# A transformer block on one core: routing picks moved from the end of a step into the next step's attention heads

## The chip, the cores and the metric

One core of a Trainium2 chip (trn2). The metric is the device time of one launch in microseconds, the median of the runs. Engines: TensorE (PE), VectorE (DVE), ScalarE (ACT), GpSimd (POOL) and SyncE (SP, here only DMA issues).

## The reference

A diffusion backbone layer over 2048 latent tokens of width 1024 with 256 context tokens, all in fp32. The part that the change touches is the end of the mixer and the routing of the mixture of experts:

```python
s_band = where(valid, q @ k_band * ATT_SCALE, NEG_INF); s_ctx = q @ kc * ATT_SCALE
p = softmax(concat([s_sink, s_ctx, s_band]))          # 8 heads, 256 + 384 keys for 128 queries
att = p_ctx @ vc + p_band @ v_band
x = x + g1 * (concat([rms_norm(att), rms_norm(hy)]) @ w_out)
h = modulate(rms_norm(x, norm2_w), sh2, sc2)
g_val, g_idx = top_k(softmax(h @ router_g_w + router_g_b), 1)          # 4 groups
e_val, e_idx = top_k(softmax((h @ router_e_w + router_e_b)[g_idx]), 2) # 8 experts in the group
gate = g_val * e_val / sum(e_val)
x = x + g2 * sum_k gate_k * expert_k(h)                                # 32 experts
```

## The kernel before

The program runs six stages, one behind the other, with a barrier between them: filters, modulation and the normed rows (stages 1 and 2), the input projection (3), the long convolution (4), attention with output projection and routing (5), the experts (6). The change is in stage 5 alone, lines 1374 to 1925.

Stage 5 works on 16 tiles of 128 tokens in a software pipeline. `pipeline` calls each engine's `step` for n = -1 to 18, unrolled. In step n the engines do, side by side: the scores of tile n+1 (`scores`, named `nx` in the code), softmax-turning and values of tile n (`values`, `t`), the output projection of tile n-1 (`project`, `pj`), the residual, norm and router product of tile n-2 (`route`, `ro`), and the placing of tile n-3 in the expert table (`place`, `pl`). All five are in force in steps 3 to 14. Each engine runs its own list in the order in which the code is written, and waits on semaphores for the others, so the place of a call in `step` is the order of the work.

The eight heads of a step are the thread along which the rest is strung. For head p:

- TensorE (`head`, L1614) turns a piece of the last tile's exponentials (L1624) and makes the scores of the next tile: two products (L1633, L1635) into `S`. There is one `S`, so the product of head p waits for `sm`, which VectorE raises when the mask of head p-1 is added.
- VectorE (`head`, L1804) adds the mask and takes the maximum (L1811), and makes the negative scaled maximum `nm` (L1815).
- ScalarE copies the turned piece (`copies`, L1724) and takes the exponential in place (`exponentials`, L1730).

Between the heads VectorE does, in this order: `residual(ro, 1)` ahead of head 0 (the second half of x + g1 * mix, L1858 and L1859, raises `res`), the normalised residual `xn` behind head 2 (L1869, waits for `n2d`), the left half of `h2T` and the copy `pxs` behind head 4 (L1876, L1882), the low part `mixl` of the mixer rows ahead of head 7 (L1888), and behind head 7 the logits `lg` (L1894) and the picks. The picks are three functions of 5, 7 and 5 small operations, in which each waits for the one before (`do`, L1795): `pick_group` finds the best of 4 group logits, `pick_first` the best of its 8 experts, `pick_second` the second best. Behind them come the sink term (L1901 to L1909), the scaling of the attention (L1911), the first half of the next residual and the two norm factors (L1923, L1924).

TensorE, around these: behind head 3 it turns `xn` (L1671), then `tile_values(0)` (L1647); behind head 4 two small prefix products for placing (L1679, L1680); behind head 6 it turns the mixer rows (L1689); behind head 7 the router product (L1697), `tile_values(1)`, `project_half(0)` (L1661 to L1663, 24 products, waits for `mixl`), the turn of the values (L1655) and `project_half(1)`.

ScalarE squares the residual for its norm (L1747) between head 0's copies and head 0's exponential. GpSimd turns the square into the factor `n2` (L1553, L1545) and raises `n2d`, and places the picked experts (L1561 to L1593). SyncE stores the residual once `res` is up and `xn` once `xnd` is up, and loads the next rows.

In the names of tiles, sb_ is SBUF and ps_ PSUM: `pr` the probabilities, `mx` and `nm` the maxima, `x` (x2) the residual, `xn` the normalised one, `lg` the logits, `r` (r4) and `oh` scratch and one-hot rows of the picks, `esk` and `rsum` the sink term and the sums.

## Time and profile before

| | us |
|---|---|
| median of 3 runs | 2790.48 (2790.44 to 2838.61) |
| the profiled execution | 2790.44 |
| its span, first to last instruction | 2788.7 |
| stage 5: first score product to the last scatter into the table | 1179.2 to 1824.9 |
| first mask operation of step 2 to the first of step 3 | 1279.20 to 1314.60 |
| TensorE busy (share of the span) | 2381.4 (85%) |
| VectorE busy | 1327.5 (48%) |
| ScalarE busy | 1101.3 (39%) |
| GpSimd busy | 496.8 (18%) |

Busy times are those of one execution, start to end of each instruction; waits on semaphores are not in them. They are averages over stages with different limits, so the stage of the change has to be read by itself.

### The profile page before, as it was taken

What the parts mean: (1) busy time and instruction counts of PE and PEld (TensorE: products, weight loads), DVE (VectorE), ACT (ScalarE), POOL (GpSimd) and SP (SyncE); (2) the same over time, 40 slices, a digit from 0 to 9 for tenths busy, and PEclk for the clock granted to TensorE, in tenths of its full rate; (3) what the DMA queues carried; (4) which work ended last, traced back from release to release, by engine and by line L of the source; (5) the groups of instructions that cost most, each with busy time, mean ns of one, the idle gap of its engine ahead of it and who ended that gap; (6) DMA issues with size and microseconds to landing.
All of it is one profiled execution on the core that took longest, in us unless ns stands there. A gap on an engine that the chain in (4) does not pass through costs nothing. (4 is left out here: it accounts for less than half of the span.)

```text
span 2788.7 us, 41917 instructions
## 1 busy us (share of the span) xinstructions
PE 2381.4 (85%) x14659; PEld 1456.9 (52%) x14660; DVE 1327.5 (48%) x2279; ACT 1101.3 (39%) x1975; POOL 496.8 (18%) x839
## 2 busy tenths in 40 slices
PE   4887999999968999569999999729788988778997
PEld 1334643444435666336666666516555655445664
DVE  5645375112113555344555555327455665435674
ACT  2543121111113444154555555226455555435563
POOL 1651010000001111000222222311121122221211
PEclk8998999999988999769999999759899999989999
DMA  4983121121136353332222221158876987575894
GB/s 167 325 270 118 32 47 34 46 61 45 31 109 153 88 130 94 94 88 69 64 64 64 67 63 52 51 218 302 281 229 209 360 295 244 192 229 159 300 316 121
DMA packets 239628, 409.88 MB, mean 147 GB/s; under 512 B 25059, under 2 KB 127979, under 8 KB 234691
## 3 DMA queue, kind: packets, MB, share of 16 engines
q1 hardware_dynamic: 161461, 334.11, 35.8%
q0 software_dynamic: 18416, 44.58, 6.9%
q10 hardware_dynamic: 59616, 29.38, 3.9%
q8 instruction: 87, 1.43, 0.2%
q14 instruction: 48, 0.39, 0.0%
HBM read 341.43 MB, written 74.49 MB: 149 GB/s over the span
## 5 line engine op out<-in xcount | busy, mean ns | idle before, releaser
L797 PE MATMUL ps_proj<-sb_hT,sb_win 128*128 128x512 f32 x768 | 334.5, 595 | 7.6 <-DVE sb_rot L902 6.0
L797 PEld LDWEIGHTS ps_proj<-sb_hT,sb_win 128*128 128x128 f32 x768 | 145.2, 191 | 188.7 <-issue 181.9
L2348 PE MATMUL ps_byp<-sb_w,sb_gT 128*128 128x512 f32 x512 | 236.7, 606 | 2.9 <-ACT sb_gT L2163 2.9
L2074 DVE TENSOR_TENSOR sb_w1l<-sb_raw,sb_w1h 128x1024 fp32r<-128x1024 f32 x128 | 148.2, 1219 | 169.4 <-ACT sb_w1h L2135 169.4
L1811 DVE CUSTOM_DVE_ANT_0 sb_pr<-ps_S,sb_mask 128x640 f32<-128x640 f32 x128 | 105.2, 822 | 125.6 <-PE ps_S L1635 125.6
L1633 PE MATMUL ps_S<-sb_kT,sb_qb 64*128 64x256 f32 x256 | 95.8, 457 | 69.5 <-DVE sb_mx L1811 51.9
L1730 ACT ACTIVATE sb_pr<-sb_pr,sb_nm 128x640 f32<-128x640 f32 x128 | 106.3, 830 | 115.9 <-DVE sb_nm L1815 115.9
L2074 DVE TENSOR_TENSOR sb_w3l<-sb_raw,sb_w3h 128x1024 fp32r<-128x1024 f32 x128 | 150.4, 1216 | 0.8 <-ACT sb_w3h L2135 0.8
L744 PE MATMUL ps_proj<-sb_hT,sb_win 128*128 128x512 f32 x320 | 143.1, 601 | 8.9 <-DMA sb_win<-in_w_in 8.3
L912 DVE TENSOR_SCALAR sb_hyv<-sb_hu,sb_cols 128x2048 f32<-128x2048 f32 x12 | 16.2, 1347 | 279.5 <-ACT sb_hu L866 279.5
L1345 POOL TENSOR_TENSOR sb_zr<-sb_zr,sb_skip 128x512 f32<-128x512 f32 x32 | 40.0, 1279 | 610.8 <-DMA sb_skip<-in_hy_skip 456.2
L866 ACT COPY sb_hu<-ps_proj 128x512 f32<-128x512 f32 x48 | 28.1, 586 | 299.3 <-PE ps_proj L797 299.3
L2348 PEld LDWEIGHTS ps_byp<-sb_w,sb_gT 128*128 128x128 f32 x512 | 93.9, 194 | 98.5 <-issue 93.8
L2135 ACT CAST sb_w3h<-sb_raw 128x1024 fp32r<-128x1024 f32 x128 | 127.7, 1053 | 37.0 <-PE ps_bh L2337 30.7
L2299 PE MATMUL ps_btp<-sb_ident,sb_xg 128*128 128x128 f32 x424 | 67.3, 294 | 76.6 <-DMA sb_xg<-scr_xn,sb_rows_in 76.6
L1635 PE MATMUL ps_S<-sb_kT,sb_qb 64*128 64x384 f32 x256 | 125.9, 574 | 0.0
L2135 ACT CAST sb_w1h<-sb_raw 128x1024 fp32r<-128x1024 f32 x128 | 124.5, 1050 | 0.6 <-DMA sb_raw<-in_exp_w 0.6
L1724 ACT COPY sb_pt<-ps_PT 128x512 f32<-128x512 f32 x160 | 89.3, 580 | 85.2 <-PE ps_PT L1624 85.2
L2337 PE MATMUL ps_bh<-sb_w1h,sb_bxh 128*128 128x512 f32 x256 | 111.1, 434 | 13.0 <-DVE sb_bxl L2086 12.4
L1301 DVE TENSOR_TENSOR sb_ab<-sb_ab,ps_gp 128x1024 f32<-128x1024 f32 x64 | 75.3, 1217 | 77.1 <-PE ps_gp L1110 77.1
L744 PEld LDWEIGHTS ps_proj<-sb_hT,sb_win 128*128 128x128 f32 x320 | 61.6, 193 | 86.0 <-issue 77.4
L1661 PE MATMUL ps_M<-sb_woh,sb_mixh 128*128 128x512 f32 x256 | 104.0, 406 | 0.0
(289 smaller groups left out, 4999.1 us busy)
## 6 DMA issues: line engine op xcount, KB each, us to landing
sb_raw<-in_exp_w SPq DMA_DIRECT2D x64, 2048.0 KB, 17.9
sb_w<-in_exp_w SPq DMA_DIRECT2D x32, 2048.0 KB, 9.6
sb_ada<-in_ada_w SPq DMA_DIRECT2D x16, 1536.0 KB, 8.2
scr_filt<-sb_fout ACTq DMA_DIRECT2D x128, 128.0 KB, 4.4
sb_yh<-scr_filt SPq DMA_DIRECT2D x64, 256.0 KB, 5.0
sb_win<-in_w_in SPq DMA_DIRECT2D x9, 1024.0 KB, 5.3
sb_xr<-in_x SPq DMA_DIRECT2D x16, 512.0 KB, 5.3
sb_gt<-scr_hy_in SPq DMA_DIRECT2D x8, 1024.0 KB, 7.3
```

The costliest lines, as they stand in the source:

```text
L744: ins = pe.matmul(mp[:, n % 4, 0:N], w[:, pc % 3, k, (ct % 2) * P:(ct % 2 + 1) * P], rhs, start=(k == 0), stop=(k == KT - 1))
L797: ins = pe.matmul(mp[:, (NQ + n) % 4, :], w[:, pc % 3, k, (ct % 2) * P:(ct % 2 + 1) * P], g.hT[:, k, c * 512:(c + 1) * 512], start=(k == 0 ...
L1633: pe.matmul(S[:, 512 - C:512], qb[nx.par][HD:2 * HD, h, :], g.kT[HD:2 * HD, kv, 0:C], start=True, stop=True)
L1635: pe.matmul(S[:, 512:512 + 3 * P], qb[nx.par][0:HD, h, :], g.kT[0:HD, kv, bass.ds(nx.n * P, 3 * P)], start=True, stop=True).then_inc(qk, 1)
L1661: pe.matmul(M[:, half, :], mixh[:, k, :], woh[:, k, cs], start=(k == 0), stop=False)
L1724: act.copy(pt[:, 4 * c:4 * c + 4, :].rearrange("p a t -> p (a t)"), PT[:, (t.par + c) % 2, :])\
L1730: act.activation(pr[:, p, :], pr[:, p, :], ACT.Exp, bias=nm[:, nx.par, p:p + 1], scale=SCALE, accum_out=rsum[:, nx.par, p:p + 1]).then_inc ...
L1811: ve.tensor_tensor_reduce(out=pr[:, p, :], in0=S[:, 512 - C:512 + 3 * P], in1=mask[:, edge, :], scale=1.0, scalar=-3e38, op0=ALU.add, op1= ...
L2074: ve.tensor_tensor(piece(low[m], part), piece(raw13[par][:, m], part), piece(high[m], part).bitcast(F32), ALU.subtract).then_inc(lo[m], 1)
L2135: act.copy(piece(high[m], part), piece(raw13[par][:, m], part)).then_inc(hi[m], 1)
L2337: ins = pe.matmul(hp[:, m, :], a[:, k, :], b[m][:, k, :], start=(k == 0 and j == 0), stop=(k == KT - 1 and j == 2))
L2348: ins = pe.matmul(yp[:, part, :], gT[:, f, :], w2[par][:, f, part * 512:(part + 1) * 512], start=(f == 0), stop=(f == FT - 1), skip_group_ ...
```

## The change

The picks leave the end of the step. They now run one step later, for the tile that is being placed (`pl` in place of `ro`), and in three pieces: `pick_group` behind head 0, `pick_first` behind head 1, `pick_second` behind head 2. On VectorE `residual(ro, 1)` moves from ahead of head 0 to behind it, `xn` from behind head 2 to behind head 3, `lg` from behind head 7 to ahead of it, and `mixl` from ahead of head 7 to behind it. On ScalarE the square moves from ahead of head 0's exponential to behind it. TensorE, GpSimd and SyncE run the same instructions in the same order. The line numbers of stage 5 shift by a few.

```diff
@@ -1715,7 +1715,7 @@
             def step(t, scores, values, project, route, place):
                 nx, pj, ro, pl = t.back(-1), t.back(1), t.back(2), t.back(3)
 
-                def copies(p):
+                def head(p):
                     if values:
                         if p == 0 and isinstance(t.n, int) and t.n == 0:
                             act.wait_ge(filled, 16)
@@ -1723,8 +1723,6 @@
                             act.wait_ge(tp, 10 * t.n + c + 1)
                             act.copy(pt[:, 4 * c:4 * c + 4, :].rearrange("p a t -> p (a t)"), PT[:, (t.par + c) % 2, :])\
                                .then_inc(tc, 1)
-
-                def exponentials(p):
                     if scores:
                         act.wait_ge(nmx, 8 * nx.n + p + 1)
                         act.activation(pr[:, p, :], pr[:, p, :], ACT.Exp, bias=nm[:, nx.par, p:p + 1],
@@ -1735,17 +1733,13 @@
                         act.activation(woh[:, p, :], wo[:, p, :], ACT.Identity, scale=g.cols[:, C_GN + p:C_GN + p + 1])\
                            .then_inc(wo_hi, 1)
 
-                def head(p):
-                    copies(p)
-                    exponentials(p)
-
-                copies(0)
+                head(0)
+
                 if route:
                     act.wait_ge(res, ro.n + 1)
                     wait(act, sqa, min(ro.n + 2, NT) if isinstance(ro.n, int) else ro.n + 2)
                     wait(act, xnd, ro.n)
                     act.activation(xn[ro.par][:, :], x2[ro.par][:, :], ACT.Square, accum_out=n2[:, 3:4]).then_inc(sq2, 1)
-                exponentials(0)
                 head(1)
                 head(2)
                 head(3)
@@ -1822,22 +1816,22 @@
                 def one_hot(out, x, m, n):
 
                     do(ve.scalar_tensor_tensor(out=out, in0=x, scalar=m, in1=rank8[:, 0:n], op0=ALU.is_equal, op1=ALU.mult))
-                    do(ve.tensor_reduce(out=r4[:, ro.par, 9:10], in_=out, axis=AX.X, op=ALU.max))
-                    return ve.tensor_scalar(out, out, r4[:, ro.par, 9:10], None, ALU.is_equal)
+                    do(ve.tensor_reduce(out=r4[:, pl.par, 9:10], in_=out, axis=AX.X, op=ALU.max))
+                    return ve.tensor_scalar(out, out, r4[:, pl.par, 9:10], None, ALU.is_equal)
 
                 def pick_group():
-                    x, c = lg[:, ro.par, 0:NG], r4[:, ro.par, :]
-                    ve.wait_ge(lgd, ro.n + 1)
-                    wait(ve, picked, ro.n)
-                    wait(ve, gex, ro.n - 1)
+                    x, c = lg[:, pl.par, 0:NG], r4[:, pl.par, :]
+                    ve.wait_ge(lgd, pl.n + 1)
+                    wait(ve, picked, pl.n)
+                    wait(ve, gex, pl.n - 1)
                     ve.sem_inc(passed, 1)
                     do(ve.tensor_reduce(out=c[:, 1:2], in_=x, axis=AX.X, op=ALU.max))
                     do(ve.tensor_scalar(c[:, 0:1], c[:, 1:2], -1.0, None, ALU.mult))
                     do(one_hot(oh[:, 0, 0:NG], x, c[:, 1:2], NG))
 
                 def pick_first():
-                    c = r4[:, ro.par, :]
-                    do(ve.tensor_tensor(selg[:, :, :], lg[:, ro.par, NG:].rearrange("p (a c) -> p a c", a=NG),
+                    c = r4[:, pl.par, :]
+                    do(ve.tensor_tensor(selg[:, :, :], lg[:, pl.par, NG:].rearrange("p (a c) -> p a c", a=NG),
                                         oh[:, 0, 0:NG].unsqueeze(2).broadcast_to([P, NG, EPG]), ALU.mult))
                     do(ve.tensor_tensor(selg[:, 0:2, :], selg[:, 0:2, :], selg[:, 2:4, :], ALU.add))
                     do(ve.tensor_tensor(oh[:, 3, :], selg[:, 0, :], selg[:, 1, :], ALU.add))
@@ -1845,7 +1839,7 @@
                     do(one_hot(oh[:, 1, :], oh[:, 3, :], c[:, 1:2], EPG))
 
                 def pick_second():
-                    c = r4[:, ro.par, :]
+                    c = r4[:, pl.par, :]
                     do(ve.scalar_tensor_tensor(out=oh[:, 3, :], in0=oh[:, 1, :], scalar=-3e38, in1=oh[:, 3, :],
                                                op0=ALU.mult, op1=ALU.add))
                     do(ve.tensor_reduce(out=c[:, 2:3], in_=oh[:, 3, :], axis=AX.X, op=ALU.max))
@@ -1860,14 +1854,21 @@
 
                 if values and isinstance(t.n, int) and t.n == 1:
                     ve.wait_ge(ld_later, 16 * len(later))
+                head(0)
                 if route:
                     residual(ro, 1).then_inc(res, 1)
-                for p in range(3):
-                    head(p)
+                if place:
+                    pick_group()
+                head(1)
+                if place:
+                    pick_first()
+                head(2)
+                if place:
+                    pick_second()
+                head(3)
                 if route:
                     ve.wait_ge(n2d, ro.n + 1)
                     ve.tensor_scalar(xn[ro.par][:, :], x2[ro.par][:, :], n2[:, 0:1], None, ALU.mult).then_inc(xnd, 1)
-                head(3)
                 head(4)
                 if route:
                     ve.wait_ge(t2, ro.n + 1)
@@ -1882,19 +1883,16 @@
                     ve.tensor_copy(pxs[:, :, :], R[:, 64:192].rearrange("p (a b) -> p a b", a=2)[:, :, 0:NE]).then_inc(pxr, 1)
                 head(5)
                 head(6)
+                if route:
+                    ve.wait_ge(rt, ro.n + 1)
+                    wait(ve, rec_ok, ro.n - 1)
+                    ve.tensor_tensor(lg[:, ro.par, :], R[:, 0:NG + NE], rb[:, :], ALU.add).then_inc(lgd, 1)
+                head(7)
                 if project:
                     ve.wait_ge(t1a, pj.n + 1)
                     wait(ve, op, 2 * pj.n)
                     ve.tensor_tensor(mixl[:, :, :].rearrange("p k t -> p (k t)"), M[:, :, :].rearrange("p a b -> p (a b)"),
                                      mixh[:, :, :].rearrange("p k t -> p (k t)").bitcast(F32), ALU.subtract).then_inc(t1v, 1)
-                head(7)
-                if route:
-                    ve.wait_ge(rt, ro.n + 1)
-                    wait(ve, rec_ok, ro.n - 1)
-                    ve.tensor_tensor(lg[:, ro.par, :], R[:, 0:NG + NE], rb[:, :], ALU.add).then_inc(lgd, 1)
-                    pick_group()
-                    pick_first()
-                    pick_second()
                 if scores:
                     wait(ve, att, nx.n - 1)
                     ve.wait_ge(nmx, 8 * nx.n + 8)
```

VectorE at the start of a step, from the second residual operation to head 3 (a steady one; L1811 with L1815 is a head, written as two rows for the mask and its accumulator), before:

```order
L1859 TENSOR_TENSOR sb_x_0<-sb_x_0,sb_xres 128x512
L1811 ISA sb_pr,sb_mx<-ps_S,sb_mask 128x640
L1811 ISA sb_mx 128x1
L1815 TENSOR_SCALAR sb_nm<-sb_mx,sb_nsink 128x1
L1811 ISA sb_pr,sb_mx<-ps_S,sb_mask 128x640
L1811 ISA sb_mx 128x1
L1815 TENSOR_SCALAR sb_nm<-sb_mx,sb_nsink 128x1
L1811 ISA sb_pr,sb_mx<-ps_S,sb_mask 128x640
L1811 ISA sb_mx 128x1
L1815 TENSOR_SCALAR sb_nm<-sb_mx,sb_nsink 128x1
L1869 TENSOR_SCALAR sb_xn_0<-sb_x_0,sb_n 128x1024
L1811 ISA sb_pr,sb_mx<-ps_S,sb_mask 128x640
```

The same place of the changed kernel, from head 0 (L1805 and L1809 are its mask and `nm`, L1852 and L1853 the residual, L1828 on the group pick, L1793 the wait of `do`):

```order
L1805 ISA sb_pr,sb_mx<-ps_S,sb_mask 128x640
L1805 ISA sb_mx 128x1
L1809 TENSOR_SCALAR sb_nm<-sb_mx,sb_nsink 128x1
L1852 TENSOR_TENSOR sb_x_0<-ps_M,sb_g1row 128x512
L1793 ISA
L1853 TENSOR_TENSOR sb_x_0<-sb_x_0,sb_xres 128x512
L1828 TENSOR_REDUCE sb_r<-sb_lg 128x1
L1793 ISA
L1829 TENSOR_SCALAR sb_r<-sb_r 128x1
L1793 ISA
L1818 SCALAR_TENSOR_TENSOR sb_oh<-sb_lg,sb_r,sb_rank 128x4
L1793 ISA
```

And a little further on in the changed kernel, the end of `pick_second` and head 3 with what follows:

```order
L1793 ISA
L1820 TENSOR_SCALAR sb_oh<-sb_oh,sb_r 128x8
L1805 ISA sb_pr,sb_mx<-ps_S,sb_mask 128x640
L1805 ISA sb_mx 128x1
L1809 TENSOR_SCALAR sb_nm<-sb_mx,sb_nsink 128x1
L1871 TENSOR_SCALAR sb_xn_0<-sb_x_0,sb_n 128x1024
L1805 ISA sb_pr,sb_mx<-ps_S,sb_mask 128x640
L1805 ISA sb_mx 128x1
L1809 TENSOR_SCALAR sb_nm<-sb_mx,sb_nsink 128x1
```

Head 0 now precedes the residual, seven operations of residual and group pick stand between head 0 and head 1, most with a wait, and `xn` (L1871, before L1869) stands behind head 3 instead of ahead of it.

VectorE at the end of the heads, from head 6 on, before:

```order
L1811 ISA sb_pr,sb_mx<-ps_S,sb_mask 128x640
L1811 ISA sb_mx 128x1
L1815 TENSOR_SCALAR sb_nm<-sb_mx,sb_nsink 128x1
L1888 TENSOR_TENSOR sb_mixl<-ps_M,sb_mixh 128x1024
L1811 ISA sb_pr,sb_mx<-ps_S,sb_mask 128x640
L1811 ISA sb_mx 128x1
L1815 TENSOR_SCALAR sb_nm<-sb_mx,sb_nsink 128x1
L1894 TENSOR_TENSOR sb_lg<-ps_R,sb_rb 128x36
L1834 TENSOR_REDUCE sb_r<-sb_lg 128x1
L1799 ISA
L1835 TENSOR_SCALAR sb_r<-sb_r 128x1
```

and in the changed kernel:

```order
L1805 ISA sb_pr,sb_mx<-ps_S,sb_mask 128x640
L1805 ISA sb_mx 128x1
L1809 TENSOR_SCALAR sb_nm<-sb_mx,sb_nsink 128x1
L1889 TENSOR_TENSOR sb_lg<-ps_R,sb_rb 128x36
L1805 ISA sb_pr,sb_mx<-ps_S,sb_mask 128x640
L1805 ISA sb_mx 128x1
L1809 TENSOR_SCALAR sb_nm<-sb_mx,sb_nsink 128x1
L1894 TENSOR_TENSOR sb_mixl<-ps_M,sb_mixh 128x1024
L1899 TENSOR_TENSOR sb_esk<-sb_sink,sb_nm 128x8
L1906 TENSOR_TENSOR sb_rsum<-sb_rsum,sb_esk 128x8
```

`mixl` and `lg` have changed places around head 7, and the sink term follows at once where the picks stood.

## Rows read from the trace of the kernel before

**Rows 1.** A steady stretch: us, busy PE, PEld, DVE, ACT, POOL, clock, DMA share, GB/s.

```profile
1459.00:1494.00 35.00, 32.59 (x198) 22.43 (x198) 19.01 (x59) 17.62 (x41) 8.22 (x25) 1.00 0.23 67
```

**Rows 2.** Waits of TensorE, 1281 to 1719 us: total, times, longest.

```profile
PE ps_S L1633 <- DVE sb_mx L1811: 29.6, 51, 0.9
```

**Rows 3.** Timeline of VectorE, heads 0 to 3: start, us, operation, idle before.

```profile
1490.32 0.69 DVE L1858 TENSOR_TENSOR sb_x<-ps_M,sb_g1row 128x512 f32<-128x512 f32 x1 [1.23 <-PE ps_M L1663]
...
1491.14 0.69 DVE L1859 TENSOR_TENSOR sb_x<-sb_x,sb_xres 128x512 f32<-128x512 f32 x1
...
1492.19 0.82 DVE L1811 CUSTOM_DVE_ANT_0 sb_pr<-ps_S,sb_mask 128x640 f32<-128x640 f32 x1 [0.35 <-PE ps_S L1635]
...
1494.18 0.83 DVE L1811 CUSTOM_DVE_ANT_0 sb_pr<-ps_S,sb_mask 128x640 f32<-128x640 f32 x1 [0.91 <-PE ps_S L1635]
...
1497.17 0.74 DVE L1869 TENSOR_SCALAR sb_xn<-sb_x,sb_n 128x1024 f32<-128x1024 f32 x1
...
1498.17 0.82 DVE L1811 CUSTOM_DVE_ANT_0 sb_pr<-ps_S,sb_mask 128x640 f32<-128x640 f32 x1 [0.25 <-PE ps_S L1635]
```

**Rows 4.** Timeline of the same step: GpSimd, TensorE, and the mask of head 4.

```profile
1494.87 0.24 POOL L1563 TENSOR_TENSOR sb_pick<-sb_oh 128x32 f32<-128x32 f32 x1 [0.17 <-POOL sb_pick L1563]
...
1495.07 0.48 PE L1633 MATMUL ps_S<-sb_kT,sb_qb 64*128 64x256 f32 x1 [0.49 <-DVE sb_mx L1811]
...
1497.97 1.09 PE L1671 MATMUL ps_M<-sb_ident,sb_xn 128*128 128x128 f32 x8
...
1499.00 2.38 PE L1647 MATMUL ps_OT<-sb_pt,sb_v 128*64 128x256 f32 x20
...
1503.43 0.82 DVE L1811 CUSTOM_DVE_ANT_0 sb_pr<-ps_S,sb_mask 128x640 f32<-128x640 f32 x1 [4.18 <-PE ps_S L1635]
```

**Rows 5.** Timeline from the router product to the scaling of the attention.

```profile
1474.35 1.98 PE L1697 MATMUL ps_R<-sb_rw,sb_h2T 128*128 128x36 f32 x16
...
1475.27 1.23 DVE L1888 TENSOR_TENSOR sb_mixl<-ps_M,sb_mixh 128x1024 fp32r<-128x1024 f32 x1 [1.88 <-ACT sb_mixh L1770]
...
1476.41 0.81 DVE L1811 CUSTOM_DVE_ANT_0 sb_pr<-ps_S,sb_mask 128x640 f32<-128x640 f32 x1
...
1477.40 0.18 DVE L1894 TENSOR_TENSOR sb_lg<-ps_R,sb_rb 128x36 f32<-128x36 f32 x1
...
1477.76 0.16 DVE L1834 TENSOR_REDUCE sb_r<-sb_lg 128x1 f32<-128x4 f32 x1 [0.17 <-DVE sb_lg L1894]
...
1478.56 0.51 PE L1661 MATMUL ps_M<-sb_woh,sb_mixh 128*128 128x512 f32 x1
...
1479.37 0.19 DVE L1840 TENSOR_TENSOR sb_selg<-sb_lg,sb_oh 128x32 f32<-128x32 f32 x1
...
1481.65 0.17 DVE L1849 SCALAR_TENSOR_TENSOR sb_oh<-sb_oh 128x8 f32<-128x8 f32 x1
...
1483.06 0.16 DVE L1901 TENSOR_TENSOR sb_esk<-sb_sink,sb_nm 128x8 f32<-128x8 f32 x1
...
1484.82 0.69 DVE L1911 TENSOR_TENSOR sb_mix<-ps_PT,sb_rsum 128x512 f32<-128x512 f32 x1 [1.19 <-PE ps_PT L1655]
```

**Rows 6.** Timeline of TensorE in step 0.

```profile
1208.78 0.79 PE L1633 MATMUL ps_S<-sb_kT,sb_qb 64*128 64x256 f32 x1 [2.80 <-DVE sb_mx L1811]
...
1215.80 4.53 PE L1647 MATMUL ps_OT<-sb_pt,sb_v 128*64 128x256 f32 x20 [1.06 <-ACT sb_pt L1724]
...
1234.89 3.89 PE L1647 MATMUL ps_OT<-sb_pt,sb_v 128*64 128x256 f32 x20 [1.06 <-ACT sb_pt L1724]
```

**Rows 7.** The clock in step 0, columns as rows 1.

```profile
1207.00:1221.00 14.00, 9.55 (x36) 4.65 (x37) 7.71 (x13) 6.95 (x12) 0.00 (x0) 0.51 0.00 0
```

**Rows 8.** Timeline of steps 15 and 16: second residual operation, xn, its transposes.

```profile
1739.78 0.69 DVE L1859 TENSOR_TENSOR sb_x<-sb_x,sb_xres 128x512 f32<-128x512 f32 x1
...
1742.80 0.75 DVE L1869 TENSOR_SCALAR sb_xn<-sb_x,sb_n 128x1024 f32<-128x1024 f32 x1 [2.33 <-POOL sb_n L1545]
...
1772.43 1.97 PE L1671 MATMUL ps_M<-sb_ident,sb_xn 128*128 128x128 f32 x8 [4.69 <-DVE sb_xn L1869]
```

## The prediction

> **What bounds the kernel now.** I read four views, in this order. The stretches by time come first: the change touches only stage 5 (scores, softmax, values, projection, routing of 16 query tiles), which lies between 1179 and 1824 us of the span; everything outside keeps its order on every engine. A step of that stage in its steady part takes 35.4 us, and TensorE is busy for 32.59 of 35 us at full granted clock, VectorE for 19.01 [rows 1]. So VectorE has slack on average, and the question is only where in the step it has it.
>
> The waits answer that. In the steady part TensorE waits for one thing: the next score product waits until VectorE has added the mask to the last one and freed the one score tile, 29.6 us in 51 waits [rows 2]. The timeline of heads 0 to 3 shows the loop behind it: mask to mask 1.99 us (1492.19 to 1494.18), of which VectorE idles 0.91 us for the product, and TensorE idles 0.49 us for VectorE [rows 3, 4]. Nothing else lies between two heads, so whatever VectorE does there beyond those 0.91 us goes into the step.
>
> The end of the step is the opposite. After head 7 VectorE runs the routing picks, 5.30 us of tiny dependent operations (1477.76 to 1483.06, each waiting for the one before), and when it comes to scale the attention (L1911) it still waits 1.19 us for TensorE, which is in the middle of `project_half` [rows 5]. The picks cost nothing today. The `residual` at the start of a step costs nothing either: VectorE ends it at 1491.83, and the first mask then still waits 0.35 us for its scores [rows 3].
>
> **The change part by part.** No instruction is added or removed; on TensorE, GpSimd and SyncE none is moved. Five moves, priced for a steady step; there are 12 steps (3 to 14) with both a score tile and picks.
>
> 1. *`residual(ro, 1)` and `pick_group` between head 0 and head 1.* From a mask operation to the next free slot on VectorE it is 0.99 us (L1811 to L1894, 1476.41 to 1477.40 [rows 5]); `residual` takes 0.82 + 0.69 = 1.51 us (L1858 start to L1859 end [rows 3]); `pick_group` 1.61 us (L1834 to L1840 [rows 5]). Mask 0 to mask 1 becomes 0.99 + 1.51 + 1.61 = 4.11 us in place of 1.99: **+2.12 us**. Head 0's mask gains nothing by being ahead of the residual: its product is not there sooner.
> 2. *`pick_first` between head 1 and head 2.* 2.28 us (L1840 to L1849 [rows 5]): 0.99 + 2.28 = 3.27 in place of 1.99, **+1.28 us**.
> 3. *`pick_second` between head 2 and head 3.* 1.41 us (L1849 to L1901 [rows 5]): 2.40 in place of 1.99, **+0.41 us**.
> 4. *The normalised residual (L1869) behind head 3.* It used to run one head earlier, at 1497.17, 1.00 us before mask 3, in a gap where it hid; now it starts 0.99 us after mask 3. TensorE's transposes of it (L1671) start 0.80 us behind it (1497.97 [rows 4]) and stand at the head of TensorE's queue, in front of `tile_values(0)` and head 4, so all that moves by **+1.99 us**. The variance it needs is ready: ScalarE's square and GpSimd's root follow the residual by 3.0 us (1739.78 to 1742.80 [rows 8]), and L1869 now comes over 5 us after it. ScalarE's square moves behind head 0's exponential; ScalarE has room, as each head is now longer.
> 5. *`lg` ahead of head 7 and `mixl` behind it.* `lg` waits for the router product, which ends at 1474.35 + 1.98 = 1476.33; mask 7 follows at about 1476.6, where it stood before (1476.41); `mixl` starts 0.99 us later and takes 1.23 us, so it ends at about 1478.9, and `project_half(0)`, which wants it at 1478.56 [rows 5], waits **+0.35 us** (bounds 0 and 0.6). Behind it everything waits for TensorE as before; the esk and rsum steps come earlier and still wait for TensorE's transposes.
>
> That is 2.12 + 1.28 + 0.41 + 1.99 + 0.35 = 6.15 us a step by waits alone. The picks are ready for GpSimd at about mask 3; its four operations, 0.24 us and 0.17 us of gap each [rows 4], need 1.7 us, and TensorE wants their result only after the transposes, `tile_values(0)` and head 4, so this is hidden. SyncE's stores and the load of `xres` wait for `res` and start a few us later, with most of a step before anyone needs them.
>
> 6. *The granted clock.* TensorE's idle time ahead of the second product becomes 0.49 + 2.12 = 2.6 us, ahead of the third 0.49 + 1.28 = 1.8 us, and the wait ahead of the transposes grows by 1.99 us. The kernel has one place like it: step 0, where VectorE also computes `wol` between heads. There TensorE idled 2.80 us before a score product, the clock stood at 0.51 over the next 14 us, practically all at the low one of its two levels (1.2 of 2.4 GHz), and `tile_values` behind it took 4.53 and, in a second such place, 3.89 us, not 2.38 [rows 4, 6, 7]. So I expect the clock to fall in the heads of nearly every step and to come back in the dense work behind L1671. While it is low, the late score products are mostly covered by the inserted VectorE work (only the fourth is not, I take 0.3 us). The dense work loses between 0 (the clock holds) and 0.88 + 2.15 = 3.03 us (transposes 1.97 instead of 1.09 [rows 4, 8], `tile_values` 4.53 instead of 2.38). The nearest rows lost 2.15 and 1.51 us; I take 2.0. Together **+2.3 us**.
>
> The Trainium skill ("TensorE: Matmul & The Clock Gate", Loop structure matters more than you think) says that a VectorE copy-out between groups of matmuls does not break TensorE's warmth, and blames waits for DMA. By that the term would be 0 and the sum 28 us lower. The wait of 2.80 us in step 0 was for VectorE and no DMA, and the clock fell, so I go by the row.
>
> 7. *Steps without scores.* In steps 15, 16 and 17 the heads of VectorE are empty, so the picks stand in a row between residual and L1869. L1869 started 3.02 us after the second residual operation (1739.78 to 1742.80 [rows 8]); now that is 0.69 + 5.30 = 5.99 us, +2.97 each, 8.9 us, and TensorE waits for it in all three. In step 15 the transposes' clock may fall: +2.0. Step 2 has residual and L1869 but no picks: 0.99 + 1.51 - 1.99 = 0.51, + 1.99 + 0.35 = 2.9 us. Step 18 does the last picks in place of step 17's end: 0. Together 13.8 us.
>
> Sum: 12 x (6.15 + 2.3) = 101.4, + 13.8 = **115 us**. The profiled execution took 2790.44 us (span 2788.7 and 1.7 around it), the median of the runs is 2790.48, so both give **2905 us**, 4.1% slower.
>
> **The rivals.**
> *A, the clock holds.* For: 2.6 us is shorter than the 2.80 seen, and steady steps idle 0.9 us without a fall. Against: three idle stretches in a row within 11 us. Then 12 x 6.15 + 11.8 = 86: 2876 us.
> *B, the clock stays low longer*, into heads 4 to 7 or `tile_values(1)`. Priced as a second 2.15 us [rows 4, 6] in each of 12 steps: +26, 2931 us. Against: behind L1671 the work is dense; the longest wait for a mask in the steady part is 0.9 us [rows 2].
> *C, the spread picks fit in VectorE's gaps and the step keeps its length (not slower).* VectorE idles 0.91 + 0.91 + 0.25 us before masks 1 to 3 and 4.18 us before mask 4 [rows 3, 4], 6.25 us together, against 1.51 + 5.30 = 6.81 us moved in. If only the sum of the gaps mattered, a step would grow by 0.6 us: 12 x 0.6 = 7 us, with item 7's 11.8 without its clock 2809 us, within 2%. It decides on whether TensorE can run ahead of the masks; the 0.49 us waits before each product say no, since with one score tile a late mask is a late product, and the 4.18 us come after the transposes that L1869 holds up.
> The Trainium skill ("Perfetto Trace Analysis", Optimizing Scalar/DVE Operations) advises to break work up where VectorE is not saturated but causes bubbles on other engines; by it the 5.30 us chain, cut in three, could give something back. Here the chain causes no bubble where it stands: at L1911 VectorE waits for TensorE.
>
> **How the numbers follow.** Forecast (waits and clock) 0.63; A 0.17; B 0.14; C 0.04; 0.02 for something that makes it faster. The time is that of the forecast, 2905. A's 2876 with its terms 10 us too high gives the low end, 2866; B gives 2932. A change of this kernel can be told from none at about 2%, 56 us: the forecast, A and B lie above 2846, C within it. Slower 0.93, within 2% 0.06, faster 0.01.
>
> **What would show it.** In the changed profile, steady steps: mask 0 to 1 about 4.1 us, 1 to 2 3.3, 2 to 3 2.4 to 2.7; L1671's waits for xn 2 us longer; the total of TensorE waiting for the masks in the heads up from 29.6 us to some 70 us; a wait of about 0.3 us before L1661; the step near 44 us; granted clock under 0.9 in the steady stretches, where it is 1.00; `tile_values(0)` above 2.38 us. The prediction is wrong if the masks keep 1.99 us, if something ahead of head 0 turns out to be shorter, or if the clock stays at 1.00 (then A).

## The result and the profile after

The changed kernel took 2919.08 us (median of 4 runs, 2916.41 to 2922.04), against 2791.38 for the kernel before beside it: a ratio of **1.046, 95% interval 1.0437 to 1.0482**, so 4.6% slower. The profiled execution took 2915.82 us with a span of 2914.1, 125.4 us more than the execution shown of before.

Nearly all of it is in stage 5. From the first score product to the start of the last scatter into the table it was 644.7 us (1179.2 to 1823.9; the table at the start of this document counts the scatter itself too) and is 768.8 us: +124.1. A steady step, from the first mask to the first mask of the next, was 35.52 us (the 35.4 of the prediction is step 2) and is 44.31. The stretches of time of the changed kernel show such a step whole, then its slow part, then what follows it up to the same part of the next step (us, busy PE, PEld, DVE, ACT, POOL with instructions, granted clock, DMA share, GB/s):

```profile
1491.60:1535.91 44.31, 36.04 (x202) 24.25 (x201) 19.04 (x60) 18.03 (x42) 8.84 (x26) 0.88 0.19 54
1498.10:1508.30 10.20, 6.19 (x25) 3.55 (x26) 4.14 (x15) 2.51 (x6) 1.16 (x4) 0.50 0.44 140
1508.30:1542.40 34.10, 29.84 (x178) 20.70 (x174) 14.89 (x45) 15.53 (x37) 7.68 (x22) 1.00 0.11 28
```

TensorE's busy time grew by 2.9 us to 36.04 though its instructions are the same, and in 8.3 us of the step (2.4 before) it runs nothing. [rows 1] had the clock at 1.00 throughout; now there is one stretch at 0.50, the low level of 1.2 GHz, in each step from 3 to 14, always at the same place in the step, some 6.5 to 16.7 us behind its first mask.

The waits of TensorE in the changed kernel, 1281 to 1830 us (total, times, longest):

```profile
PE ps_S L1633 <- DVE sb_mx L1805: 73.1, 50, 3.0
PE ps_M L1671 <- DVE sb_xn L1871: 26.1, 13, 2.1
PE ps_M L1661 <- DVE sb_mixl L1894: 1.9, 12, 0.2
```

The first answers to [rows 2], 29.6 us there; the other two did not exist in that stretch. VectorE through heads 0 to 4 of a steady step, in the order of [rows 3] (start, us, operation, idle before):

```profile
1491.60 0.82 DVE L1805 CUSTOM_DVE_ANT_0 sb_pr<-ps_S,sb_mask 128x640 f32<-128x640 f32 x1 [3.12 <-PE ps_S L1635]
...
1492.60 0.68 DVE L1852 TENSOR_TENSOR sb_x<-ps_M,sb_g1row 128x512 f32<-128x512 f32 x1
...
1494.03 0.15 DVE L1828 TENSOR_REDUCE sb_r<-sb_lg 128x1 f32<-128x4 f32 x1
...
1495.79 0.82 DVE L1805 CUSTOM_DVE_ANT_0 sb_pr<-ps_S,sb_mask 128x640 f32<-128x640 f32 x1 [0.29 <-DVE sb_oh L1820]
...
1499.20 0.82 DVE L1805 CUSTOM_DVE_ANT_0 sb_pr<-ps_S,sb_mask 128x640 f32<-128x640 f32 x1 [0.29 <-DVE sb_oh L1820]
...
1501.14 0.23 DVE L1818 SCALAR_TENSOR_TENSOR sb_oh<-sb_oh,sb_r,sb_rank 128x8 f32<-128x8 f32 x1 [0.49 <-DVE sb_r L1845]
...
1501.99 0.83 DVE L1805 CUSTOM_DVE_ANT_0 sb_pr<-ps_S,sb_mask 128x640 f32<-128x640 f32 x1
...
1502.99 0.79 DVE L1871 TENSOR_SCALAR sb_xn<-sb_x,sb_n 128x1024 f32<-128x1024 f32 x1
1511.42 0.82 DVE L1805 CUSTOM_DVE_ANT_0 sb_pr<-ps_S,sb_mask 128x640 f32<-128x640 f32 x1 [7.64 <-PE ps_S L1635]
```

The starts of the masks give 4.19, 3.41, 2.79 and 9.43 us between them, where it was 1.99, 1.99, 1.99 and 5.27 [rows 3, 4]. Masks 1 and 2 no longer wait for a product: what is named ahead of them is VectorE's own last pick, 0.29 us. The product is the one that waits. TensorE in the same step:

```profile
1496.67 0.48 PE L1633 MATMUL ps_S<-sb_kT,sb_qb 64*128 64x256 f32 x1 [2.68 <-DVE sb_mx L1805]
...
1500.09 0.79 PE L1633 MATMUL ps_S<-sb_kT,sb_qb 64*128 64x256 f32 x1 [1.91 <-DVE sb_mx L1805]
...
1503.84 1.97 PE L1671 MATMUL ps_M<-sb_ident,sb_xn 128*128 128x128 f32 x8 [2.10 <-DVE sb_xn L1871]
1505.73 3.63 PE L1647 MATMUL ps_OT<-sb_pt,sb_v 128*64 128x256 f32 x20
...
1522.29 0.50 PE L1661 MATMUL ps_M<-sb_woh,sb_mixh 128*128 128x512 f32 x1 [0.16 <-DVE sb_mixl L1894]
```

The waits of 2.68 and 1.91 us stand where 2.6 and 1.8 were forecast. The product at 1496.67 still takes 0.48 us, the one at 1500.09 takes 0.79: the clock fell between them. Behind it the transposes take 1.97 in place of 1.09 and `tile_values(0)` 3.63 in place of 2.38 [rows 4]. From head 4 on every duration is the old one.

Ahead of mask 3 the step above differs from most. In 10 of the 12 steps VectorE is through with `pick_second` before the slow product is, and mask 3 waits for that product, 2.72 or 2.73 us behind mask 2. In the next step:

```profile
1544.39 0.79 PE L1633 MATMUL ps_S<-sb_kT,sb_qb 64*128 64x256 f32 x1 [1.92 <-DVE sb_mx L1805]
...
1546.24 0.82 DVE L1805 CUSTOM_DVE_ANT_0 sb_pr<-ps_S,sb_mask 128x640 f32<-128x640 f32 x1 [0.25 <-PE ps_S L1635]
```

### The profile page after: what moved, and what is told of

The parts are those of the page before. It is cut to its first block and busy times, and to the rows that moved or that the text cites. A ratio compares the mean times of both kernels' runs of the same rounds, so it can differ in the third digit from the quotient of the medians.

```text
span 2914.1 us, 41917 instructions
## 1 busy us (share of the span) xinstructions
PE 2423.4 (83%) x14659; PEld 1479.3 (51%) x14660; DVE 1324.9 (45%) x2279; ACT 1100.2 (38%) x1975; POOL 502.0 (17%) x839
## 3 DMA queue, kind: packets, MB, share of 16 engines
q8 instruction: 87, 1.43, 0.2%
## 5 line engine op out<-in xcount | busy, mean ns | idle before, releaser
L797 PEld LDWEIGHTS ps_proj<-sb_hT,sb_win 128*128 128x128 f32 x768 | 145.8, 192 | 189.8 <-issue 182.9
L1633 PE MATMUL ps_S<-sb_kT,sb_qb 64*128 64x256 f32 x256 | 102.5, 485 | 113.8 <-DVE sb_mx L1805 96.1
L1805 DVE CUSTOM_DVE_ANT_0 sb_pr<-ps_S,sb_mask 128x640 f32<-128x640 f32 x128 | 105.3, 823 | 192.9 <-PE ps_S L1635 185.6
L1635 PE MATMUL ps_S<-sb_kT,sb_qb 64*128 64x384 f32 x256 | 135.0, 612 | 0.0
L1633 PEld LDWEIGHTS ps_S<-sb_kT,sb_qb 64*128 64x128 f32 x256 | 42.9, 209 | 148.5 <-DVE sb_mx L1805 123.6
L1661 PE MATMUL ps_M<-sb_woh,sb_mixh 128*128 128x512 f32 x256 | 104.4, 408 | 3.5 <-DVE sb_mixl L1894 3.5
```

The costliest lines, as they stand in the source:

```text
L797: ins = pe.matmul(mp[:, (NQ + n) % 4, :], w[:, pc % 3, k, (ct % 2) * P:(ct % 2 + 1) * P], g.hT[:, k, c * 512:(c + 1) * 512], start=(k == 0 ...
L1633: pe.matmul(S[:, 512 - C:512], qb[nx.par][HD:2 * HD, h, :], g.kT[HD:2 * HD, kv, 0:C], start=True, stop=True)
L1635: pe.matmul(S[:, 512:512 + 3 * P], qb[nx.par][0:HD, h, :], g.kT[0:HD, kv, bass.ds(nx.n * P, 3 * P)], start=True, stop=True).then_inc(qk, 1)
L1661: pe.matmul(M[:, half, :], mixh[:, k, :], woh[:, k, cs], start=(k == 0), stop=False)
L1805: ve.tensor_tensor_reduce(out=pr[:, p, :], in0=S[:, 512 - C:512 + 3 * P], in1=mask[:, edge, :], scale=1.0, scalar=-3e38, op0=ALU.add, op1= ...
```

## The experiments

Ratios are to the kernel before on the same chip, with 95% intervals, and need not be the exact quotient of the two medians; a step is a steady one, first mask to first mask. "Masks" are the distances between the starts of its masks (before: 1.99, 1.99, 1.99, 5.27, 2.40, 1.98, 4.11, 15.78).

### The four moves, each alone

**The residual alone behind head 0.** VectorE's `residual` and ScalarE's square, nothing else (the edit of VectorE):

```diff
+                head(0)
                 if route:
                     residual(ro, 1).then_inc(res, 1)
-                for p in range(3):
+                for p in range(1, 3):
                     head(p)
```

> The kernel before, with one move of the change: residual(ro, 1) behind head 0 on VectorE, and the square behind head 0's exponential on ScalarE. Theory of the prediction: mask 0 to mask 1 is 0.99 + 1.51 = 2.50 us in place of 1.99, nothing else moves: +0.5 us in each of 13 steps (2 to 14), 2797 to 2798 us, clock 1.00 in the steady stretches. Rival (gaps hide it, or head 0 gains from coming first): 2790 us or less.

2804.35 us against 2795.43, ratio 1.0028 (1.0008 to 1.0048). Mask 0 to 1 became 2.43 us. But a step takes 35.96 us in 5 of the 12 full steps and 37.46 in the other 7. Two neighbouring steps of this kernel:

```profile
1462.34:1499.80 37.46, 34.66 (x202) 23.66 (x201) 19.19 (x59) 18.04 (x42) 9.03 (x26) 0.95 0.22 64
1499.80:1535.76 35.96, 33.17 (x202) 22.77 (x201) 19.40 (x59) 18.04 (x42) 9.02 (x26) 1.00 0.24 67
```

The waits, +0.44 us, came as expected. That the clock would stay was wrong: in seven steps it fell around the transposes (1.97 and 2.71 us in place of 1.09 and 2.38) and cost 1.5 us, though no product waited longer than 0.92 us, as long as the longest of before [rows 2]. In both steps shown the three products behind masks 0, 1 and 2 waited the same 0.49, 0.92 and 0.37 us; in one the clock then fell and in the other it held.

**The picks alone.** `pick_group` behind head 0, `pick_first` behind head 1, `pick_second` ahead of head 3 behind `xn`, which stays where it was:

```diff
+                head(0)
+                if place:
+                    pick_group()
+                head(1)
+                if place:
+                    pick_first()
+                head(2)
...
                     ve.tensor_scalar(xn[ro.par][:, :], x2[ro.par][:, :], n2[:, 0:1], None, ALU.mult).then_inc(xnd, 1)
+                if place:
+                    pick_second()
                 head(3)
```

> The kernel before, with the picks alone moved into the next step: group pick behind head 0, first pick behind head 1, second pick behind head 2 and behind xn; residual, xn, lg, mixl where they were. Theory: mask 0 to 1 is 0.99 + 1.61 = 2.60, mask 1 to 2 is 0.99 + 2.28 = 3.27; the second pick hides in the 4.18 us gap before mask 4; +1.9 us in 12 steps and +1.6 in the last three, 2818 us if the clock holds, about 2842 if it falls in each step. Rival (gaps of VectorE hide the pieces): within 10 us of before.

2859.42 us, ratio 1.0229 (1.0191 to 1.0268): more than either branch. Masks mostly 2.85, 3.42, 3.1 to 3.5, then 5.3 to 7.2; steps of 39.2 to 41.0. The end of the step, mask 7 to the next mask 0, kept its 15.78 us with the picks gone from it, so there they had cost nothing. The clock fell in every step from 3 to 14. One of them, and its transposes and values, which wait for nothing and are slow by the clock alone:

```profile
1473.27:1514.06 40.79, 36.10 (x202) 24.33 (x201) 19.26 (x59) 18.03 (x43) 8.59 (x26) 0.92 0.21 59
```

```profile
1482.00 1.97 PE L1671 MATMUL ps_M<-sb_ident,sb_xn 128*128 128x128 f32 x8
1483.90 3.83 PE L1647 MATMUL ps_OT<-sb_pt,sb_v 128*64 128x256 f32 x20
```

**`xn` alone behind head 3.**

```diff
-                for p in range(3):
+                for p in range(4):
                     head(p)
...
                     ve.tensor_scalar(xn[ro.par][:, :], x2[ro.par][:, :], n2[:, 0:1], None, ALU.mult).then_inc(xnd, 1)
-                head(3)
                 head(4)
```

> The kernel before, with xn alone moved behind head 3. Theory: TensorE's transposes of it start 1.99 us later in 13 steps: +26 us, 2816 us if the clock holds; the idle time ahead of them is 2.6 us, and if that brings the clock down, another 2.0 us in 12 to 13 steps, about 2841 us. Rival (TensorE makes it up in head 4's gap): 2790 us.

2828.59 us, ratio 1.0111 (1.0076 to 1.0146). Ten of the twelve full steps take 37.51 us, 35.52 + 1.99, with the clock at 1.00; mask 3 to 4 is 7.26. TensorE there:

```profile
1480.02 1.09 PE L1671 MATMUL ps_M<-sb_ident,sb_xn 128*128 128x128 f32 x8 [1.99 <-DVE sb_xn L1869]
1481.04 2.38 PE L1647 MATMUL ps_OT<-sb_pt,sb_v 128*64 128x256 f32 x20
```

A wait of 1.99 us ahead of this work, and nothing in it slows down.

**`lg` and `mixl` alone exchanged around head 7.** The picks stay behind them at the end of the step.

```diff
                 head(6)
+                if route:
...
+                    ve.tensor_tensor(lg[:, ro.par, :], R[:, 0:NG + NE], rb[:, :], ALU.add).then_inc(lgd, 1)
+                head(7)
                 if project:
...
-                head(7)
```

> The kernel before, with lg ahead of head 7 and mixl behind it, picks behind both at the end of the step. Theory: project_half waits for mixl 0.1 to 0.35 us in 14 steps, and the picks end 1.2 us later but still ahead of TensorE's turned values: 2792 to 2795 us. Rival (the picks now end too late and hold the scaling of the attention): over 2800 us.

2796.05 us, ratio 1.0011 (0.9992 to 1.003): no difference in the total. The step is 35.75, +0.23 us (masks 6 to 7 4.22, 7 to 0 15.89).

With the clock taken out, the four moves alone cost 0.44, 2.29 (from the run below that holds the clock), 1.99 and 0.23: 4.95 us. Together they cost 6.35 (below). Most of the other 1.4 us is the gap of 0.91 us ahead of a mask [rows 3], which can be spent once. `residual` alone and `pick_group` alone each have it to themselves between heads 0 and 1 (0.44 + 0.86 = 1.30 us); together they cost 2.19. And `pick_second` alone makes mask 3 late by 1.1 us but gives it back before mask 4, since `xn` is already through; with `xn` behind head 3 it stays in the path, at 0.45.

### The clock, held by extra work

The next runs separate the waits from the clock: TensorE gets products that nobody reads, with operands that lie there, into a part of PSUM that is free. They stand where it would wait for VectorE, so they should fill idle time and lengthen little.

**The changed kernel with such products, first try.**

```diff
+                FILL = {2: 12, 3: 8, 4: 12}
+                def filler(count):
+                    for _ in range(count):
+                        pe.matmul(R[:, 256:512], mixh[:, 0, :], woh[:, 0, 0:256], start=True, stop=True)
...
+                        if p in FILL and place:
+                            filler(FILL[p])
                         wait(pe, sm, 8 * nx.n + p)
...
+                if scores and place:
+                    filler(FILL[4])
                 if route:
                     pe.wait_ge(xnd, ro.n + 1)
```

> The changed kernel with extra products on TensorE that nobody reads, into unused columns of the router's PSUM tile: 12 ahead of the wait for mask 1, 8 ahead of mask 2, 12 ahead of the wait for xn, in steps 3 to 14. They fill idle time only. Clock theory: the granted clock stays at 1.00 in the steady stretches, masks 0 to 3 keep 4.18, 3.42 and about 2.4 us, the step falls from 44.35 to about 41.8 us, 12 x 2.5 = 30 us back: about 2888 us. Rival (the whole loss is waits, the low clock covers itself): about 2918 us, or more with the added work.

2911.61 us, ratio 1.0413 (1.0383 to 1.0442). The clock was at 1.00 in the steady steps, yet a step took 43.25 us. The edit does more than was meant: the key 4 was meant for the products ahead of `xn`, but it also put 12 ahead of head 4's product, where TensorE does not wait. Of the 44 products of a step 12 thus stood in the path (mask 3 to 4 was 8.7 us).

**The kernel before with the same products**, as a control, with the same 12 too many:

> Control: the kernel before with the same extra products in the same places. Its clock is at 1.00 there already and TensorE idles only 0.5 us ahead of each product, so here the 12, 8 and 12 extra products (about 0.11 us each, 3.5 us together) cost what does not fit in 0.5 + 0.5 + 0.6 us: about +1.9 us a step, +23 us, 2815 us. If they cost less than that, the change's kernel gets them for nothing too; if they cost more than 3.5 us a step, the run before this one is not a clean test.

2843.27 us, ratio 1.0175 (1.0146 to 1.0204); steps of 39.57, +4.05 us where +1.9 was expected. The product ahead of mask 2 came 0.86 us late, and mask 3 to 4 was 8.08. It shows that the extra products cost time where TensorE has no gap for them, and that they speed nothing up where the clock is up already. As a measure of the clock in the change neither of the two serves.

**The changed kernel with the products in the gaps only**, 12 ahead of head 2's scores, 8 ahead of head 3's, 12 ahead of the transposes:

```diff
-                FILL = {2: 12, 3: 8, 4: 12}
+                FILL = {2: 12, 3: 8}
...
                 if scores and place:
-                    filler(FILL[4])
+                    filler(12)
```

> The changed kernel with the extra products of e5, without the 12 that e5 also had ahead of head 4's scores, where TensorE has no idle time (1.5 us a step of added work). Clock theory: step 43.25 less 1.4 = 41.8 us, 2.5 us a step below the change's 44.35, about 30 us below the change. Rival (the low clock of the change cost nothing): as the change or above.

2888.51 us against 2793.57, ratio 1.0337 (1.0308 to 1.0366). A step and the place in it where the change was slow:

```profile
1528.18:1570.05 41.87, 37.16 (x234) 26.67 (x233) 19.05 (x60) 18.05 (x42) 8.86 (x26) 1.00 0.20 58
```

```profile
1537.51 1.68 PE L1617 MATMUL ps_R<-sb_woh,sb_mixh 128*128 128x256 f32 x12
...
1540.07 1.09 PE L1680 MATMUL ps_M<-sb_ident,sb_xn 128*128 128x128 f32 x8 [0.88 <-DVE sb_xn L1880]
1541.09 2.38 PE L1654 MATMUL ps_OT<-sb_pt,sb_v 128*64 128x256 f32 x20
```

32 more products in a step, and it is 2.4 us shorter than the same step of the change (1535.91 to 1580.22): 41.87 against 44.31. The transposes are back at 1.09 and the values at 2.38. Mask 3 no longer waits for a product, and comes 2.44 us behind mask 2 in place of 2.73:

```profile
1538.22 0.82 DVE L1814 CUSTOM_DVE_ANT_0 sb_pr<-ps_S,sb_mask 128x640 f32<-128x640 f32 x1
```

The span fell from 2914.1 to 2885.6 us, and steps 3 to 14 together by 28.3. This is the clock's part of the loss in these steps, some 28 of 125 us. What is left, 41.87 - 35.52 = 6.35 us a step, is waits: masks 4.18, 3.42, 2.44, 7.31, 2.41, 1.98, 4.22, 15.91.

**The picks alone, with 8 products ahead of head 2's scores and 12 ahead of head 3's:**

```diff
+                FILL = {2: 8, 3: 12}
```

> e2 (only the picks moved, in three pieces) with extra products ahead of the waits for masks 1 and 2 (8 and 12). Theory: waits of the pieces 0.86 + 1.43 = 2.3 us a step, the other 3 us of e2's step (40.8 us) are the clock: step 37.8 us, 12 x 2.3 + some 8 us in the last steps, 2825 to 2832 us. Rival (the second pick ahead of mask 3 costs the rest): 2855 us.

2832.67 us, ratio 1.0146 (1.012 to 1.0173), step 37.81 at full clock, as expected:

```profile
1465.69:1503.50 37.81, 35.48 (x222) 25.20 (x221) 19.27 (x59) 18.05 (x43) 8.59 (x26) 1.00 0.22 64
```

So of the picks' +5.3 us in the step shown, 2.29 are waits and 3.0 the clock.

### Is it the place of the picks?

**All three picks behind head 3**, ahead of the one large gap of VectorE, 4.18 us [rows 4]; the prefix products that need them, and the copy `pxs`, go behind head 6. All else as before (the edit of VectorE, without `pxs`):

```diff
                 head(3)
+                if place:
+                    pick_group()
+                    pick_first()
+                    pick_second()
                 head(4)
...
-                    pick_group()
-                    pick_first()
-                    pick_second()
```

> The kernel before with all picks in one block behind head 3 of the next step, where VectorE idles 4.18 us before mask 4; the two prefix products on TensorE and the copy pxs behind head 6, so that nobody waits for the picks early. Theory: 5.3 us of picks less the gap of 4.18 us, +1.3 us in 12 steps, clock at 1.00, and a few us in the last steps: 2808 to 2820 us. Rival (any place in the heads costs what the pieces cost, as in the change): 2860 us or more.

2876.52 us (four runs, 2857 to 2901), ratio 1.0318 (1.0274 to 1.0363), far above the 2808 to 2820 expected. The waits are as expected, mask 3 to 4 6.4 to 6.7 in place of 5.27. But steps took 37.0 to 44.3 us. In one of the long ones, from head 5 on, a stretch of time and then TensorE's rows:

```profile
1477.60:1494.70 17.10, 16.91 (x68) 11.18 (x68) 6.65 (x22) 7.79 (x19) 6.63 (x21) 0.50 0.01 1
```

```profile
1477.76 0.79 PE L1633 MATMUL ps_S<-sb_kT,sb_qb 64*128 64x256 f32 x1 [1.79 <-DVE sb_mx L1811]
...
1487.25 3.63 PE L1697 MATMUL ps_R<-sb_rw,sb_h2T 128*128 128x36 f32 x16
1490.81 4.25 PE L1647 MATMUL ps_OT<-sb_pt,sb_v 128*64 128x256 f32 x20
```

One wait of 1.79 us, then 17.1 us at the low clock in which TensorE is busy for 16.91. The router product takes 3.63 us in place of 1.98 [rows 5]. This is what rival B had, a clock that stays low; it did not happen in the change, but it did here.

**The same with 10 products ahead of head 5's scores and 4 ahead of head 6's:**

```diff
+                FILL = {5: 10, 6: 4}
```

> e7 (all picks behind head 3) with extra products on TensorE ahead of the waits for masks 4 and 5 (10 and 4), steps 3 to 14. Theory: the wait of e7 is only about 1.4 us a step, the rest of its loss is the low clock that this wait brings and that the later heads do not end; with TensorE kept busy every step is about 37 us as in e7's best steps: 2815 to 2825 us. Rival (the late picks hold GpSimd and through it the end of the step): e7's 2860 to 2877 us.

2826.06 us, ratio 1.0114 (1.0089 to 1.014). Every step is at 36.9 to 37.3 us:

```profile
1466.10:1503.23 37.13, 34.76 (x216) 24.49 (x215) 19.45 (x60) 18.01 (x43) 8.63 (x26) 1.00 0.22 64
```

```profile
1487.30 2.38 PE L1654 MATMUL ps_OT<-sb_pt,sb_v 128*64 128x256 f32 x20
```

With 14 unread products a step the span of the profiled execution fell from 2855.3 to 2826.2 us, by 29, and the four runs now lie between 2825 and 2828 us. In one piece behind head 3 the picks cost less by waits than spread (1.5 against 2.29 us a step), and still more than at the end of the step, where they cost nothing.

### What would be faster

**The left half of `h2T` cut in two**, in the kernel before: two of its four operations behind head 4, two with `pxs` behind head 5.

```diff
-                    for k in range(4):
+                    for k in range(2):
...
                 head(5)
+                if route:
+                    for k in range(2, 4):
```

> The kernel before with VectorE's four h2T pieces split: two behind head 4, two and the copy pxs behind head 5. Theory: mask 4 to mask 5 falls from 2.40 to 1.99 us, since 0.99 + 0.68 us now fit beside the product; -0.4 us in 13 steps, about 5 us less than the kernel before (0.2%). Rival (TensorE waits later for h2T or GpSimd's later start holds something): no gain or a loss.

2791.29 us against 2796.20 (medians of 12 and 17 runs), ratio 0.9983 (0.9968 to 0.9999). VectorE in this kernel:

```profile
1435.50 0.72 DVE L1876 TENSOR_SCALAR sb_h2T<-ps_M,sb_scale,sb_mods 128x128 f32<-128x128 f32 x2
1436.49 0.82 DVE L1811 CUSTOM_DVE_ANT_0 sb_pr<-ps_S,sb_mask 128x640 f32<-128x640 f32 x1 [0.27 <-PE ps_S L1635]
1437.49 0.72 DVE L1881 TENSOR_SCALAR sb_h2T<-ps_M,sb_scale,sb_mods 128x128 f32<-128x128 f32 x2
1438.48 0.82 DVE L1811 CUSTOM_DVE_ANT_0 sb_pr<-ps_S,sb_mask 128x640 f32<-128x640 f32 x1
```

Each half fits in a gap, and mask 4 to 5 is 1.99 in place of 2.40; mask 6 to 7 takes some of it back (4.48 for 4.11). The step is 35.25, 0.27 us shorter. The total is shorter by 0.17%, with an interval that only just leaves out no difference at all; the shorter step is the firmer evidence.

**That, and 36 unread products ahead of the transposes of steps 16 and 17**, where the clock is low [rows 8]:

```diff
+                if route and not values:
+                    filler(36)
                 if route:
```

> The kernel before with the split of h2T (v1) and, in steps 16 and 17, where TensorE idles 4.7 us ahead of the wait for xn and runs at the low clock behind it, 36 extra products into the idle values tile ahead of that wait. Theory: -3.5 us for the split; the transposes, mixer turns and router product behind the waits run at the full clock, -2.5 to -5 us in each of the two steps: 9 to 12 us less than the kernel before, 0.3 to 0.4%. Rival (these stretches are bound by VectorE and GpSimd): as v1.

2790.05 us against 2793.57, ratio 0.999 (0.9974 to 1.0006). Stage 5 took 638.4 us, against 641.5 with the halves alone and 644.7 before; in step 17 the transposes, 1.97 before, are

```profile
1785.86 1.09 PE L1677 MATMUL ps_M<-sb_ident,sb_xn 128*128 128x128 f32 x8 [0.48 <-DVE sb_xn L1875]
```

The 3 us of the second part show in the stage of one profiled execution and not in the total, whose interval holds 1.

## Why the prediction was right, and where its terms were off

The total came out inside the range, 2919 against 2905, and the direction was right. Its steps:

- **The bound.** Shown: TensorE in the heads follows the masks, and each mask that comes late makes a product late. The total of the waits for the masks was put at some 70 us and is 73.1.
- **Residual and `pick_group` (+2.12).** 4.18 - 1.99 = 2.19 in the run with the clock held. The 0.99 + 1.51 + 1.61 of separate rows missed 0.07 us: VectorE idles 0.29 us between the last pick of a piece and the mask, longer than between two picks in the rows of before.
- **`pick_first` (+1.28).** 1.43, the same way.
- **`pick_second` (+0.41).** 0.45 in most steps of the run with the clock held.
- **A term that the sum left out.** In steps 3, 6, 7 and 11 VectorE stands still some 0.35 us longer than elsewhere in the picks or behind them (1501.14 above: 0.49 us between two operations). It comes at the same places in the run with the clock held and in both runs of the picks alone, so it is neither the clock nor chance. In the change it shows mostly in steps 6 and 11, since in steps 3 and 7 it runs beside the wait for the slow product. Its cause was not tested.
- **`xn` behind head 3 (+1.99).** 2.04 with the clock held, 1.99 alone.
- **The swap (+0.35).** 0.23, in the change and alone: mask 7 comes 0.11 us later, and the stretch behind it, with the wait of 0.16 us at L1661, is 0.12 longer.
- **The clock (+2.3).** The place, the kind and the size were right. Against the run with the clock held, steps 3 to 14 of the change take 28.3 us more, 2.36 a step. Of these 2.14 lie behind mask 3, in the dense work (2.0 taken), and 0.23 between masks 2 and 3 (0.3 taken, for the late fourth product; it is 0.29 in most steps). That the 2.0 came so close is partly luck: the two rows it was taken from had lost 2.15 and 1.51 us in the values alone, which with the 0.88 of the transposes is 3.03 and 2.39, and the prediction gives no reason for going below both. The values of the change lost 1.25 us in the step shown.
- **Steps 2 and 15 to 17 (+13.8).** This term was too small: step 2 grew by 4.9 us (2.9 taken), and from the last mask to the last scatter it grew from 98.9 to 112.5 us, 13.6 (10.9 taken). In step 2 there are no picks, but the clock fell there too, which the prediction had left out: mask 2 to 3 is 2.61 us, 0.6 more than before, and mask 3 to 4 is 8.89, 1.6 above what the waits give. In the last steps the picks stand in a row between residual and `xn`, as [rows 8] but after:

```profile
1845.37 0.69 DVE L1853 TENSOR_TENSOR sb_x<-sb_x,sb_xres 128x512 f32<-128x512 f32 x1
...
1851.62 0.74 DVE L1871 TENSOR_SCALAR sb_xn<-sb_x,sb_n 128x1024 f32<-128x1024 f32 x1
```

```profile
1852.42 1.97 PE L1671 MATMUL ps_M<-sb_ident,sb_xn 128*128 128x128 f32 x8 [3.94 <-DVE sb_xn L1871]
```

6.25 us from one to the other against 3.02, and 5.90 and 6.15 in steps 16 and 17: together +9.2 (8.9 taken). Behind `xn` step 15 grew by 1.9 us (2.0 taken, for its clock). Step 16 grew there by 2.3, for which the prediction had nothing. Of these 1.42 are a wait that the swap makes: without heads between them, `mixl` now stands right behind `lg`, which waits for the router product, and `project_half(0)` waits for `mixl`. Before, it began there without a wait:

```profile
1896.26 0.80 PE L1661 MATMUL ps_M<-sb_woh,sb_mixh 128*128 128x512 f32 x1 [1.42 <-DVE sb_mixl L1894]
```

The other 0.9 us of step 16 go with slower products behind that wait: the clock is at 0.69 from `xn` to the next residual, where it was 0.73.

Together: steps 3 to 14 grew by 105.7 us, 77.4 by waits (6.45 a step, 6.15 taken) and 28.3 by the clock (2.36, 2.3 taken). With 4.9 and 13.6 that is 124.2, and stage 5 grew by 124.1. The prediction had 115; 4.7 of the 9 us between lie in step 2 and the last steps, 4.3 in the steady ones. Apart from two small terms, the swap and the late fourth product, the misses go one way, so the total did not come out by errors that cancel.

Of the rivals, **A** (the clock holds) was false, and its price is known: with the clock held the change stands at 1.034 (2888.51 us, where A had 2876), and some 6.4 us a step. **B** (low for longer) did not occur here, but in the run with the picks in the large gap it did, at up to 7 us a step. **C** (only the sum of VectorE's gaps counts) was false: it gave 0.6 us a step, and the waits alone took some ten times that. Work between heads 0 and 3 was not made up in the gap ahead of mask 4.

On the clock the prediction had to choose between a page and a row. The Trainium skill ("TensorE: Matmul & The Clock Gate", Loop structure matters more than you think) says that a VectorE copy-out between groups of matmuls does not break TensorE's warmth; in its pattern the next matmuls follow immediately. Here TensorE had to wait for VectorE. With waits of 2.68 and 1.91 us the clock went from 1.00 to 0.50, and the run that fills them got 2.4 us a step back. The measurement decides: carried over to such waits, as the prediction weighed it, the page's sentence would have missed 28 us of the loss.

## What to carry to other kernels

Where one buffer links two engines, look for the slack of the engine that is to get more work place by place, not as a sum: 17 tiny operations that cost nothing behind the last head cost 2.3 us a step between heads, and two pieces that each half fit into a gap do not fit together. After a change that adds waits ahead of TensorE, read the granted clock before anything else; a run with unread products in the new gaps tells in one measurement what part of a loss is the clock. Such products also take back part of a loss where a wait can't be avoided, as long as they stand only where the engine waits; no kernel here with moved picks became as fast as the one before by them. Ask the same of the steps at the edge of a pipeline: a swap worth 0.23 us in a full step cost a wait of 1.42 us in one without heads.

## What the runs showed of the hardware

- A small wait can cost several times its length through the clock. 1.3 us more ahead of one mask led to steps up to 8.8 us longer, and with 14 unread products a step all of them took 36.9 to 37.3.
- Not every wait does. 1.99 us ahead of the transposes left the clock alone in ten of twelve steps, while the residual behind head 0, with no product waiting longer than 0.92 us, brought it down in seven of twelve. The length of the single wait doesn't tell it: with the same 0.49, 0.92 and 0.37 us ahead of three products the clock fell in one step and held in another.
- The low clock can outlast the cause: 17.1 us at 0.50 with TensorE busy for 16.91 of them.
- In the changed kernel the slow stretch stood at the same place in every step from 3 to 14, while with the residual alone it came in 7 of 12: the same loss can look like a fixed cost in one kernel and like chance in another.
